# Fetching half of the token slots by a gather with row numbers made on chip, ahead of most weights

**Profiler page.** The page is one execution under the profiler, slowest core; times in us unless marked ns, Lnnn a source line. Parts: engine busy times, 40 slices in busy tenths (PEclk is TensorE's granted clock), DMA queues, the critical chain, the costliest instruction groups (busy, mean ns, idle before and its releaser), DMA issues.

```text
span 705.2 us, 8742 instructions; the slowest of 8 cores (697.4 to 705.2 us)
## 1 busy us (share of the span) xinstructions
PE 587.6 (83%) x2976; PEld 403.4 (57%) x2976; DVE 592.7 (84%) x896; ACT 450.7 (64%) x630; POOL 115.3 (16%) x97
## 2 busy tenths in 40 slices
PE   2799899999988988999988978999759769646275
PEld 2667688878656755678955545433426754246220
DVE  4899798898997999899979877889789999749940
ACT  3787977786866988988977866778735852023000
POOL 1000000010010000000010000001063575348740
PEclk9999999999978999999988997999969758768588
DMA  8999999999999999999999999999999999999994
GB/s 278 339 337 336 342 329 339 343 343 344 312 341 316 310 348 338 336 347 321 349 339 347 346 316 347 342 345 345 326 338 345 341 341 323 346 326 342 338 319 151
DMA packets 34172, 232.90 MB, mean 330 GB/s; under 512 B 5627, under 2 KB 5643, under 8 KB 5843
## 3 DMA queue, kind: packets, MB, share of 16 engines
q1 hardware_dynamic: 24048, 174.34, 73.1%
q0 software_dynamic: 9920, 57.93, 24.1%
q10 hardware_dynamic: 160, 0.07, 0.1%
HBM read 245.71 MB, written 0.26 MB: 349 GB/s over the span
## 4 chain that ended last, share of the span: by engine, by line
PE 37%; DVE 28%; DMA 17%; issue 8%; ACT 7%; another core or an unknown queue 1%; POOL 0%; POOLq 0%; DVEq 0%; SPq 0%; ACTq 0%
DVE wlo L1409 11%; DMA raw<-in_units 10%; PE PS L899 6%; PE PS L900 5%; PE PS L909 4%; ACT whi L550 4%; PE PS L910 4%; DVE raw L1775 3%; DMA raw<-in_expert_u,eidx 3%; PE PS L955 3%; DMA gx<-in_expert_v,vidx 3%; PE PS L894 2%; DVE gx L1775 2%; PE PS L896 2%; PE PS L895 2%
## 5 line engine op out<-in xcount | busy, mean ns | idle before, releaser
L1409 DVE TENSOR_TENSOR wlo<-raw,whi 128x1024 fp32r<-128x1024 f32 x328 | 388.8, 1231 | 35.4 <-ACT whi L550 19.1
L550 ACT ACTIVATE whi<-raw 128x1024 fp32r<-128x1024 f32 x328 | 332.4, 1052 | 92.5 <-PE PS L896 25.4
L899 PE MATMUL PS<-whi,xt 128*128 128x512 f32 x288 | 124.1, 431 | 10.1 <-DVE wlo L1409 10.0
L900 PE MATMUL PS<-wlo,xt 128*128 128x512 f32 x288 | 117.2, 407 | 0.0
L899 PEld LDWEIGHTS PS<-whi,xt 128*128 128x128 f32 x288 | 57.2, 199 | 30.0 <-DVE wlo L1409 12.1
L900 PEld LDWEIGHTS PS<-wlo,xt 128*128 128x128 f32 x288 | 57.1, 198 | 9.6
L909 PE MATMUL PS<-whi,heads_t 128*64 128x512 f32 x128 | 58.3, 456 | 2.0 <-DVE wlo L1409 2.0
L910 PE MATMUL PS<-wlo,heads_t 128*64 128x512 f32 x128 | 54.5, 426 | 0.0
L955 PE MATMUL PS<-const,ev 64*128 64x32 f32 (+2 forms) x272 | 38.1, 284 | 15.2 <-ACT ev L645 10.3
L955 PEld LDWEIGHTS PS<-const,ev 128*128 128x128 f32 (+1 forms) x272 | 36.3, 202 | 25.0 <-ACT ev L645 13.7
L469 POOL TENSOR_TENSOR kt<-kt,sig 128x1024 f32<-128x1024 f32 x2 | 6.4, 3182 | 191.7 <-ACT sig L627 191.7
(11 more groups left out here) (414 smaller groups left out, 907.3 us busy)
## 6 DMA issues: line engine op xcount, KB each, us to landing
raw<-in_units SPq DMA_DIRECT2D x164, 1024.0 KB, 11.2
xs<-in_x_seq SPq DMA_DIRECT2D x2, 1024.0 KB, 7.9
raw<-in_expert_u,eidx POOLq DMA_INDIRECT x17
out<-ev SPq DMA_DIRECT2D x1, 256.0 KB, 3.2
raw<-in_expert_v,vidx POOLq DMA_INDIRECT x14
gx<-in_expert_u,eidx POOLq DMA_INDIRECT x9, 19.8
gx<-in_expert_v,vidx POOLq DMA_INDIRECT x9, 18.4
wg<-in_w_if POOLq DMA_DIRECT2D x1, 128.0 KB, 7.8
```

Source lines behind the costliest of these rows:

```text
L550: act.activation(whi[:, u % HI, :], raw[:, n % RAW, (u % 2) * HW:(u % 2 + 1) * HW], ACT.Copy).then_inc(hi_made, 1)
L899: pe.matmul(PS[:, b % 2, :], x, vh, start=first, stop=False)
L900: mm = pe.matmul(PS[:, b % 2, :], x, vl, start=False, stop=last)
L1409: dve.tensor_tensor(wlo[:, u % LO, :], raw[:, n % RAW, (u % 2) * HW:(u % 2 + 1) * HW], whi[:, u % HI, :].bitcast(F32), ALU.subtract).then_ ...
```

**Starting point.**

| | us |
|---|---|
| median of 3 runs | 707.74 |
| the profiled execution, its own time | 706.95 |
| its span in the trace (slowest core, 6) | 705.2 |
| spans of cores 0 to 3 | 705.1, 700.1, 701.2, 698.9 |
| spans of cores 4 to 7 | 697.4, 699.0, 705.2, 702.9 |
| DVE busy on core 6 | 592.7 (84%) |
| PE busy on core 6 | 587.6 (83%) |
| ACT busy on core 6 | 450.7 (64%) |

**Task.**

```python
xn = rms_norm(x, norm1_w)
proj = xn @ w_in
(q_m, k_m, v_m, o_m, i_m, f_m, q_a, k_a, v_a, g_m, g_a) = jnp.split(proj, cuts, axis=-1)
...
hm = mlstm_mixer(qm, km, vm, i_m + b_igate, f_m + b_fgate)
hm = rms_norm(hm, mlstm_norm_w).reshape(B, S, M_V) * jax.nn.sigmoid(o_m)
...
ha = swa_sink_attention(qa, ka, va, sinks)
y = jax.nn.sigmoid(g_m) * (hm @ w_proj_m) + jax.nn.sigmoid(g_a) * (ha @ w_proj_a)
x = x + y @ w_out
x = x + peer(rms_norm(x, norm2_w), w_peer_q, sub_keys, expert_u, expert_v)
```

**Change tried.** The first half of the slots is no longer fetched with a plain transfer. VectorE sets that half to zero. TensorE spreads the row of valid flags over the partitions, and VectorE makes from it a row number for each slot: 2p where the slot is valid, 256 + 2p where it is blank. GpSimd gathers rows by these numbers, and a number over 255 fetches nothing. SyncE issues the second half and one weight unit, then waits until the gather has been issued before it goes on with the weights. The small matmuls at the start of TensorE's program are put in another order.

```diff
+        x_rows = x_seq.rearrange("p n d -> (p n) d")
+        slot_row, x_idx = stat[:, 13:14], mst[:, 0, 0:1].bitcast(U32)
...
         def _(sp):
-            for n in range(2):
-                sp.dma_start(xs[:, n, :], x_seq[:, n, :]).then_inc(x_in[n], 16)
+            sp.dma_start(xs[:, 1, :], x_seq[:, 1, :]).then_inc(x_in[1], 16)
             for n in range(B_END * UPB):
+                if n == 1:
+                    sp.wait_ge(x_asked, 1)
                 if n >= RAW:
                     sp.wait_ge(lo_made, 2 * (n - RAW + 1))
...
             pool.memset(eps_t[:], EPS).then_inc(eps_set, 1)
+            pool.iota(slot_row, [[0, 1]], base=2 * P, channel_multiplier=2, allow_small_or_imprecise_dtypes=True).then_inc(eps_set, 1)
             pool.memset(ident, 1.0).then_inc(eye_set, 1)
...
+            pool.wait_ge(x_rows_set, 2)
+            pool.indirect_dma_start(
+                out=xs[:, 0, :], out_offset=None, in_=x_rows, in_offset=bass.IndirectOffsetOnAxis(ap=x_idx, axis=0),
+                bounds_check=2 * P - 1, oob_is_err=False
+            ).then_inc(x_in[0], 16)
+            pool.memset(stat[:, 8:9], 0.0).then_inc(x_asked, 1)
             pool.dma_start(wg[:], w_if).then_inc(wg_in, 16)
...
+            pe.wait_ge(ones_set, 1)
             pe.wait_ge(head_const_in, 16)
+            pe.matmul(PS[:, 1, 0:2], valid[0:1, 0:P], ones[0:1, 0:2], start=True, stop=True).then_inc(half_mm, 1)
             pe.matmul(PS[:, 0, 0:2], head_const[:, C_SEL:C_SEL + P], head_const[:, C_HALF:C_ROWS], start=True, stop=True
                       ).then_inc(half_mm, 1)
-            pe.wait_ge(ones_set, 1)
...
+            dve.memset(xs[:, 0, :], 0.0).then_inc(x_rows_set, 1)
+            dve.wait_ge(eps_set, 2)
             dve.wait_ge(half_mm, 1)
+            dve.scalar_tensor_tensor(x_idx, PS[:, 1, 0:1], -2.0 * P, slot_row, ALU.mult, ALU.add).then_inc(x_rows_set, 1)
+            dve.wait_ge(half_mm, 2)
             step(dve.tensor_copy(in_half, PS[:, 0, 0:2]))
```

More of the change, by code:

```diff
@@ L304, in block_program @@
         x_in = [sem(f"x_in{i}") for i in range(2)]
+        x_rows_set, x_asked = sem("x_rows_set"), sem("x_asked")
         masks_mm, masks_set, ones_set, half_mm, near_set = (
```

**Forecast.** The prediction took DMA transfers as the limit, arithmetic only in the last 46 us. Core 6 plus or minus 1 us and core 0 minus 3 lowered the maximum by 1 to 1.5, to 706.4 us, 8 in 10 between 702.8 and 709.6.

**Effect.** The edit hardly moved the run time (+0.45%).

The changed kernel takes 710.92 us (median of 9 runs, 708.77 to 712.84), the kernel before 708.2 us beside it (9 runs). The ratio is 1.0045, with a 95% interval of 1.0031 to 1.006: slower by 2.2 to 4.2 us (the ratio stands for 3.2 us, the two medians differ by 2.7). In some executions, of the kernel before as well, some cores show a lower granted clock (about 0.87 in place of 0.91) and the time is longer; the ratios leave out those that are slow by it.

A forecast was written before the change was run, and what follows sets the result against it.

The forecast's parts named there:

- the gather lands at 11 to 12 us on cores 6 and 7, the root within 1 us of before: Head of the kernel, cores 6 and 7: gathered first half estimated to land at 11 to 12 us, root moving under 1 us.
- where the change acts, the transfers are the limit and not the chain of arithmetic, and only the last 46 us are bound by arithmetic: From first slice to end, DMA engines nearly full (core 6 share 0.99 at 15 to 30 us); only last 46 us compute bound.
- cores 0 to 3 drop 1.05 MB and gain 3.1 us: First-half fetch on cores 0 to 3: all slots blank, so the 1.05 MB transfer goes, worth 3.1 us at 339 GB/s.
- no hole in the stream while the weights wait for the gather's issue: Weight stream at the head: weights go on at about 5 us, while 2 MB already queued last about 6 us.
- core 6 sets the time: Whole kernel: slowest core sets the time; before, core 6 was slowest at 705.2 us, core 0 next at 705.1.
- core 6 unchanged, core 0 faster by 3 us, so the maximum falls by 1 to 1.5 us: Sum over cores: core 6 plus or minus 1 us, core 0 minus 3, slowest core falling perhaps 1 to 1.5 us.
- The other side: Cores 6 and 7: gather shares engines with weights, lands 4 us late, stream stands still as long; 711 us, no own chance.

**Why the prediction was wrong.**

**The outcome and its main cause.** The changed kernel took 710.9 us against 708.2, a ratio of 1.0045. The cause, shown by experiment: on cores 4 to 7 the gathered half of the tokens lands at 17 to 20 us, where the kernel before had both halves by about 12 us. The norm's root, which needs both halves, begins 4.7 to 6.9 us later on these cores (5.2 on core 6), and the whole chain of arithmetic behind it moves with it: on core 6 the 61st weight unit is asked for 177.6 us after the root in both kernels, at 191.1 us before and 196.4 now. The weight stream runs dry for 4.2 to 6.8 us between 28 and 50 us on these cores (DMA share of core 6 from 0.98 to 0.79), but this is a consequence and not the cause: no engine of the changed kernel waits for a weight unit between 20 and 340 us. The medians of cores 4 to 7 rose by 4.3 to 7.0 us. That the late half is the cause is shown by experiment; that the arithmetic and not the stream carries it up to 340 us is read from the waits of one execution of each kernel. Moving the same half behind two weight units by plain transfers alone, with no gather at all, gave the same dry stretch on all cores and 714.2 us beside 707.85; fetching it by a plain transfer ahead of the weights, with all the added work left in, gave 706.8 us beside the same 707.85.

**Step: the gather lands at 11 to 12 us on cores 6 and 7, the root within 1 us of before. Wrong, and this is the step that failed.** It landed at 16.7 and 19.6 us. The estimate fits bytes counted at the full rate, one transfer behind the other. Three things stand against it: the issue only at 5 us (the flags' matmul waits for a small transfer that landed at 3.1 us on core 6), a long time from issue to landing beside other traffic (6.2 us on core 0 even where no row is fetched), and the weights, which took about half of the engines meanwhile. The queues of core 6 of the changed kernel between 8 and 12 us, with packets, MB and share of the 16 engines (q0 carries the gather, q1 the weights):

```profile
q0 software_dynamic: 78, 0.64, 49.4%
q1 hardware_dynamic: 81, 0.53, 44.2%
```

The Trainium skill, in "DMA: Bandwidth & Descriptors", section "Queues, rings and completion order", says that each DMA engine goes round between the queues that have work, a packet at a time; the 49.4% and 44.2% agree. With the weights held until the gather had landed, it landed 2.6 us earlier on core 6 and 4.5 us earlier on core 7. The same section says that a transfer's semaphore increment lands only after the engine's earlier writes of all its queues. That fits an empty gather which took 6.2 us, and 11.2 us when seven weight units were issued ahead of it in place of one; no run here isolates that rule from mere queueing.

**Step: where the change acts, the transfers are the limit and not the chain of arithmetic, and only the last 46 us are bound by arithmetic. Wrong as well.** The DMA share of 0.99 between 15 and 30 us only says that nine transfers were queued. What the engines wait for says more: on core 6 of the kernel before no engine waits for a weight unit between 20 and 340 us, where TensorE is busy 159.9 of the 170 us from 20 to 190 and ScalarE waits 53.0 us for it before it rounds weight parts; from 340 to 510 us it waits 19.3 us for weight units. So the arithmetic sets the pace from the root to about 340 us, and a root 5 us late is 5 us late for all of it. The transfers limit only behind that, and each of them is asked for when a buffer comes free, so what the arithmetic is late they are late as well.

**Step: cores 0 to 3 drop 1.05 MB and gain 3.1 us. Wrong.** Their medians moved by -0.2 to +1.0 us. With no row fetched on any core the kernel took 707.8 us against 707.85, a ratio of 1.0001. As long as the arithmetic sets the pace, bytes saved at the head only fill the seven buffers sooner, and the DMA engines wait for the first one to come free (with no row fetched, core 6 moved 274 GB/s from 28 to 50 us, against 343 before). One thing stays open: on cores 0 to 3 of the changed kernel the root began 1.0 to 1.7 us earlier in the profiled execution, and their medians show no gain from that either.

**Step: no hole in the stream while the weights wait for the gather's issue. Right** on the whole: core 6 of the changed kernel has a DMA share of 0.86 from 6 to 8 us (1.02 before), a dip worth 0.3 us, and 1.01 from 8 to 10, and with the added work and the wait kept and the half fetched plainly ahead of the weights the time was 706.8 us.

**Step: core 6 sets the time. Right, by luck.** I took 705.2 us from one execution; over 23 runs core 6 had a median of 702.2 us and core 0 one of 705.2. So core 6 had 3.0 us of slack, and of its 7.0 us of loss (to 709.2) 4.0 stood out over the old slowest core.

**Step: core 6 unchanged, core 0 faster by 3 us, so the maximum falls by 1 to 1.5 us. The sum does not follow from its terms.** With core 6 at 705.2 us and unchanged, the maximum stays where it was; no row gives the fall of 1 to 1.5 us.

**The other side.** It was named in the prediction, with 711 us: a gather that shares the engines with weights, lands 4 us late and makes the stream stand still as long. The gather's lateness and the still stream came, and the time was 710.9 us. But its path was wrong in the same place: the stream's standing still held no engine up; by the waits it is the late root that carries the loss. All slower outcomes together had a chance of 0.15.

**What to carry to other kernels.**

The first input that all arithmetic waits for belongs ahead of a deep prefetch (behind two 1 MB units the kernel took 714.2 us, ahead of them 707.85), by the shortest chain to its issue; a gather whose row numbers are made on chip puts small transfers, three engines and a launch in front of it. A DMA share near 1 shows that the queue is full, not that the transfers are the limit, and a dry stretch is not yet a loss: look at what the engines wait for. Here they waited for no weight unit up to 340 us, with a share of 0.99 and with one of 0.79 alike. Where the engines set the pace, a late start is paid in full (5.2 us at the root, 5.3 us at the 61st unit on core 6), and bytes saved at the head bought nothing.

**What the runs showed of the hardware that was not expected.**

- A gather in which no row number is in range still took 6.2 us from issue to landing beside running weight transfers (core 0), 9.1 us on core 6 with no row fetched, and 11.2 us on core 0 when seven 1 MB units had been issued ahead of it.
- A plain transfer and a gather of the same 1 MB, issued by GpSimd behind the same waits, landed alike: 17.7 and 16.7 us on core 6, 18.3 and 19.6 us on core 7.
- The Trainium skill, in "DMA: Bandwidth & Descriptors", section "Anatomy of one DMA — SWDGE (gpsimd) path", fits 2.0 us plus the bytes at 436 GB/s for a transfer issued by GpSimd; by that an empty gather would be an estimated 2 us. The measured 6.2 us on core 0, beside running weights, decides here.
